# States and rotation ahead of attention, scans inside its steps

**Profile.** The page is one execution under the profiler, slowest core; times in us unless marked ns, Lnnn a source line. Parts: engine busy times, 40 slices in busy tenths (PEclk is TensorE's granted clock), DMA queues, the critical chain, the costliest instruction groups (busy, mean ns, idle before and its releaser), DMA issues. The chain is left out here.

```text
span 1061.6 us, 20298 instructions; the slowest of 8 cores (1050.0 to 1061.6 us)
## 1 busy us (share of the span) xinstructions
PE 873.0 (82%) x7400; PEld 488.9 (46%) x7400; DVE 541.9 (51%) x967; ACT 370.5 (35%) x590; POOL 351.9 (33%) x303
## 2 busy tenths in 40 slices
PE   1557786588788777565869999999999999999997
PEld 1234443334434435433436665445556445666543
DVE  7989795455856837637312232542223363223255
ACT  5556336344456457244241231211122112113120
POOL 2589121380272361451400023431005142002243
PEclk9968897678779889787879999999999999999999
DMA  9773707921804404107569994219865315866021
GB/s 239 170 169 84 139 21 156 183 43 79 200 21 147 113 26 144 63 26 228 154 139 238 236 201 81 80 59 205 156 101 92 72 74 140 157 101 100 6 75 80
DMA packets 52592, 127.30 MB, mean 120 GB/s; under 512 B 9360, under 2 KB 25488, under 8 KB 52496
## 3 DMA queue, kind: packets, MB, share of 16 engines
q0 software_dynamic: 16592, 45.91, 27.7%
q1 hardware_dynamic: 35904, 80.09, 22.8%
HBM read 143.10 MB, written 30.10 MB: 163 GB/s over the span
## 5 line engine op out<-in xcount | busy, mean ns | idle before, releaser
L1914 PE MATMUL BIG<-d_hT,d_wgu 128*128 128x256 bf16 (+1 forms) x1376 | 233.0, 328 | 6.7 <-DVE d_actT L2017 6.7
L1914 PEld LDWEIGHTS BIG<-d_hT,d_wgu 128*128 128x128 bf16 x1376 | 135.4, 98 | 97.3 <-issue 8.0
L1926 PE MATMUL d_down<-d_wdn,d_actT 128*128 128x512 bf16 x792 | 171.4, 379 | 0.0
L2017 DVE TENSOR_TENSOR d_actT<-BIG,d_sgq 128x512 bf16<-128x512 f32 (+1 forms) x88 | 49.0, 558 | 169.7 <-PE BIG L1914 157.4
L1926 PEld LDWEIGHTS d_down<-d_wdn,d_actT 128*128 128x128 bf16 x792 | 77.5, 98 | 92.8
L1914 PE MATMUL ACC<-d_hT,d_wgu 128*128 128x256 bf16 (+1 forms) x688 | 118.0, 325 | 0.5 <-DVE d_actT L2017 0.5
L2042 POOL DMA_DIRECT2D d_wgu<-w_gate_up x62 | 33.0, 533 | 255.7 <-PE BIG L1914 167.3
L1945 ACT ACTIVATE d_sgq<-BIG 128x512 bf16<-128x512 f32 (+1 forms) x88 | 43.0, 490 | 169.1 <-PE BIG L1914 161.5
L580 PE MATMUL ACC<-tT,w_inb 128*128 128x512 bf16 (+1 forms) x288 | 80.2, 437 | 22.1 <-ACT tT L960 8.0
L1914 PEld LDWEIGHTS ACC<-d_hT,d_wgu 128*128 128x128 bf16 x688 | 67.2, 98 | 44.8 <-issue 1.0
L562 PE MATMUL TP<-identb,xb 128*128 128x128 bf16 x416 | 39.8, 258 | 57.3 <-ACT xb L931 38.4
(11 more groups left out here) (208 smaller groups left out, 1306.9 us busy)
## 6 DMA issues: line engine op xcount, KB each, us to landing
d_wgu<-w_gate_up POOLq DMA_DIRECT2D x66, 512.0 KB, 7.1
z_sc<-xr SPq DMA_DIRECT2D x18, 512.0 KB, 4.7
d_r1q<-z_sc SPq DMA_DIRECT2D x18, 512.0 KB, 12.5
xt<-xprev SPq DMA_DIRECT2D x16, 512.0 KB, 9.2
xt<-xmain SPq DMA_DIRECT2D x16, 512.0 KB, 7.0
xr<-xmain SPq DMA_DIRECT2D x16, 512.0 KB, 11.6
y_main<-d_yo SPq DMA_DIRECT2D x16, 512.0 KB, 2.6
wdn_bf<-w_down POOLq DMA_DIRECT2D x11, 512.0 KB, 11.5
```

The source lines that it names most:

```text
L1914: ins = pe.matmul(gu_bank(u, g)[:, 0:cn], lhsT=wgu[b][:, kt, g * 128:(g + 1) * 128], rhs=hT[p % 2][:, kt, c0:c0 + cn], start=kt == 0, stop ...
L1926: ins = pe.matmul(dnb[h][:], lhsT=actT[:, j, n * 128:(n + 1) * 128], rhs=wdn[:, j, h * 512:(h + 1) * 512], start=j == 0, stop=j == NJ - 1)
L2017: dv.tensor_tensor(out=actT[:, j, c0:c0 + cn], in0=gu_bank(u, 1)[:, 0:cn], in1=sgq[u % 2][:, 0:cn], op=ALU.mult).then_inc(am, 1)
```

**Old kernel.**

| what | value |
|---|---|
| median of 3 runs | 1066.15 us (1065.46 to 1066.35) |
| the profiled execution | 1063.18 us |
| span of its slowest core | 1061.6 us |
| TensorE matmul busy | 873.0 us (82%) |
| VectorE busy | 541.9 us (51%) |
| ScalarE busy | 370.5 us (35%) |
| GpSimd busy | 351.9 us (33%) |

**Reference program.**

```python
x = layer_norm(x)
q, k, v, u = split(x @ w_in)
a, new_k, new_v = window_attention(q, k, v)   # own chunk of 64 + 2 before, with sinks
# state-space mixer: complex diagonal recurrence over positions
h[t] = A_bar * h[t-1] + B_bar @ u[t]
y = Re(C @ h) + d_skip * u
y = gelu(y); s = y * sigmoid(y @ w_glu + b_glu)
mix = concat(a, s) @ w_out
h = layer_norm(alpha * x + mix)
y = layer_norm(alpha * h + (silu(h @ w_gate) * (h @ w_up)) @ w_down)
# also returned: the last 128 rows of k and v, the last states
```

**Modification.**

`states` of a strip now stands ahead of its attention, and `rotate` ahead of the first scores; the sums of the rotation, the scans and the turning are spread over the four attention steps. `hTb` is gone: the transposed h goes through `tT` as x does. The u projection of the next strip follows attention, and a q group of it stands behind each `ssm_out` tile; the groups k and v stand beside the gated product. In strip 8 the states, rotation and scan go into its attention, and the feed-forward's early products and the transposes of strip 7 stand between its `ssm_out` tiles. GpSimd's clearing of `PT` for strip 8 and the normalization roots move earlier, and so do the load of `hT0` and of the first gate weights; the first cache rows are stored behind the stacking of u. The core of the diff (order of the banks, waits and ScalarE's order follow it):

```diff
                 def rotate(s):
-                    if s > NPREV + 1:
-                        dv.wait_ge(hT_o, 16 * (s - NPREV - 1))
+                    if s > NPREV:
+                        dv.wait_ge(cat_d, 4 * (s - NPREV))
...
+                def rotate_sums(s):
...
                 def attention(s):
                     if s == NPREV:
                         proj(s + 1, FILL[0])
+                    else:
+                        states(s)
+                        mix(s - 1, 0)
+                        if s > NPREV + 1:
+                            transposes("h", s - 2, (0, 1))
                     scores(s, 0, 0)
                     scores(s, 0, 1)
                     for m in range(4):
-                        if s > NPREV:
-                            mix(s - 1, m)
+                        if s > NPREV and m < 3:
+                            mix(s - 1, m + 1)
...
                 for s in range(NPREV + 1, NSTRIP):
                     attention(s)
-                    states(s, (0,))
...
+                        proj(s + 1, U_GROUPS)
+                    if s < SAMP:
+                        for ct in range(4):
+                            ssm_out(s, (ct,))
+                            proj(s + 1, (4 + ct,))
                         kv_out(s + 1, kvo_first(s + 1))
-                        proj(s + 1, Q_GROUPS + KV_GROUPS)
+                        for half in range(2):
+                            proj(s + 1, BESIDE_GLU[half])
+                            glu(s, half)
+                        proj(s + 1, BESIDE_GLU[2])
                         kv_out(s + 1, kvo_last(s + 1))
...
+                ssm_out(SAMP, (0, 1))
+                ffn_early(0, 0)
+                ssm_out(SAMP, (2,))
+                transposes("h", SAMP - 1, (0, 1))
+                ssm_out(SAMP, (3,))
+                transposes("h", SAMP - 1, (2, 3))
+                ffn_early(0, 1)
+                glu(SAMP, 0)
                 ffn_early(1, 0)
+                glu(SAMP, 1)
                 ffn_early(1, 1)
...
-                for s in range(NPREV + 1, NSTRIP):
+                for s in range(NPREV + 1, SAMP):
+                    rotate(s)
+                    z1(s - 1, 0)
+                    rotate_sums(s)
                     for m in range(4):
-                        if s > NPREV:
-                            z1(s - 1, m)
-                        if m < TILES[s]:
-                            norm(s, m)
-                        if s > NPREV and m % 2 == 1:
-                            ln1_stats(s - 1, m - 1)
-                    if s > NPREV:
-                        ln1_means(s - 1)
-                    if s < SAMP:
-                        rotate(s)
-                        for half in range(2):
-                            scan_half(half)
-                            turn_half(s, half)
-                        carry(s)
-                    else:
-                        states_samp()
-                    y_skip(s)
+                        if m < 3:
+                            z1(s - 1, m + 1)
+                        norm(s, m)
+                        if m % 2 == 0:
+                            scan_half(m // 2)
+                        if m >= 2:
+                            ln1_stats(s - 1, 2 * m - 4)
+                        if m == 3:
+                            ln1_means(s - 1)
+                        if m % 2 == 1:
+                            turn_half(s, m // 2)
+                    carry(s)
                     if s + 2 < NSTRIP:
                         ln0_stats(s + 2)
+                    y_skip(s)
                     cat_ssm(s)
```

More of the change, by code:

```diff
@@ L75, in proj_groups @@
     return [("u", c) for c in range(4)]
-U_GROUPS, Q_GROUPS, KV_GROUPS = [0, 1, 2, 3], [4, 5, 6, 7], [8, 9]
+U_GROUPS = [0, 1, 2, 3]
+BESIDE_GLU = ((), (8,), (9,))
 def kvo_first(s):
@@ L100 @@
     ACC_SEQ += [(("pv", 4, _m, kv), "dve") for kv in range(2)]
-ACC_SEQ += [(("ssm", 4, c), "dve") for c in range(4)]
-ACC_SEQ += [(("proj", 5, n), "act") for n in (4, 5)] + [(("glu", 4, c), "act") for c in (0, 1)]
-ACC_SEQ += [(("proj", 5, 6), "act")] + [(("glu", 4, c), "act") for c in (2, 3)] + [(("proj", 5, 7), "act")]
+for _c in range(4):
+    ACC_SEQ += [(("ssm", 4, _c), "dve"), (("proj", 5, 4 + _c), "act")]
+ACC_SEQ += [(("glu", 4, c), "act") for c in range(4)]
 for _s in range(5, NSTRIP):
+    ACC_SEQ += [(("mix", _s - 1, 0, h), "dve") for h in range(2)]
     for _m in range(4):
-        if _s > 4:
-            ACC_SEQ += [(("mix", _s - 1, _m, h), "dve") for h in range(2)]
+        if _m < 3:
+            ACC_SEQ += [(("mix", _s - 1, _m + 1, h), "dve") for h in range(2)]
         if _m < TILES[_s]:
@@ L110 @@
     if _s + 1 < NSTRIP:
+        ACC_SEQ += [(("proj", _s + 1, n), "act") for n in U_GROUPS]
+    for _c in range(4):
+        ACC_SEQ += [(("ssm", _s, _c), "dve")]
+        if _s + 1 < NSTRIP:
+            ACC_SEQ += [(("proj", _s + 1, 4 + _c), "act")]
+    if _s + 1 < NSTRIP:
         ACC_SEQ += [(k, "act") for k in kvo_first(_s + 1)]
[L112 to L115, removed]
     for _h in range(2):
         if _s + 1 < NSTRIP:
-            ACC_SEQ += [(("proj", _s + 1, U_GROUPS[1 + _h]), "act")]
+            ACC_SEQ += [(("proj", _s + 1, n), "act") for n in BESIDE_GLU[_h]]
         ACC_SEQ += [(("glu", _s, c), "act") for c in (2 * _h, 2 * _h + 1)]
     if _s + 1 < NSTRIP:
-        ACC_SEQ += [(("proj", _s + 1, U_GROUPS[3]), "act")]
+        ACC_SEQ += [(("proj", _s + 1, n), "act") for n in BESIDE_GLU[2]]
+        ACC_SEQ += [(k, "act") for k in kvo_last(_s + 1)]
 ACC_SEQ += [(("mix", SAMP, _m, h), "dve") for _m in range(2) for h in range(2)]
@@ L387, in wait_acc_free, with last_proj @@
             eng.wait_ge(acc_act if ACC_ENG[n] == "act" else acc_dve, ACC_FREE[n])
+        def last_proj(s):
+            if s >= NPREV + 2:
+                return (kvo_last(s) or [("proj", s, 9)])[0]
+            return ("proj", s, {NPREV - 1: 5, NPREV: 9, NPREV + 1: 7}.get(s, 3))
         def pv_key(P):
@@ L461, in store_hT @@
                     c0 = row0(s) * 128
-                    sp.dma_start(out=dr["hT"][:, :, c0:c0 + WID[s]], in_=h_turned(s)[:, :, 0:WID[s]]).then_inc(hT_o, 16)
+                    sp.dma_start(out=dr["hT"][:, :, c0:c0 + WID[s]], in_=tT[:, :, 0:WID[s]]).then_inc(hT_o, 16)
                 def store_z1(s):
@@ L505, in _ @@
                         store_hT(s - 2)
+                    if s == SAMP:
+                        sp.wait_ge(s_mm, NSTRIP - NPREV)
+                        sp.wait_ge(hT_o, 32)
+                        for k in range(KT):
+                            sp.dma_start(out=hT0[:, k, :], in_=dr["hT"][:, k, 0:NTOK // 3]).then_inc(h_in[k], 16)
                     if s > NPREV:
@@ L521, in _ @@
                     if s == SAMP - 1:
+                        store_cache_rows(0)
                         store_cache_rows(1)
                 store_hT(SAMP - 1)
[L524 to L527, removed]
                 sp.wait_ge(h_fin, 1)
@@ L744, in attn_tr, with ssm_out @@
                     ins.then_inc(tp_mm, 1)
-                def ssm_out(s):
+                def ssm_out(s, cts=range(4)):
                     W, nch = WID[s], WID[s] // T
-                    for ct in range(4):
+                    for ct in cts:
                         bank = take_acc(("ssm", s, ct))
@@ L818, in attention @@
                     for m in range(4):
-                        if s > NPREV:
-                            mix(s - 1, m)
-                        elif m > 0:
+                        if s > NPREV and m < 3:
+                            mix(s - 1, m + 1)
+                        elif s == NPREV and m > 0:
                             proj(s + 1, FILL[m])
@@ L829, in attention @@
                             attn_tr(s, m - 1)
-                        if s > NPREV + 1 and m < 2:
-                            transposes("h", s - 2, (2 * m, 2 * m + 1))
+                        if s > NPREV + 1 and m == 1:
+                            transposes("h", s - 2, (2, 3))
                         if m == TILES[s] - 1 and s in (NPREV, SAMP):
@@ L836, in attention @@
                     if NPREV < s < SAMP:
-                        transposes("x", s + 1, (1, 2))
+                        transposes("x", s + 1, (1, 2, 3))
+                        attn_tr(s, 3)
                 pe.wait_ge(id_in, 16)
@@ L885, in _ @@
                 attention(NPREV)
-                ssm_out(NPREV)
-                proj(5, (4, 5))
+                for ct in range(4):
+                    ssm_out(NPREV, (ct,))
+                    proj(5, (4 + ct,))
                 glu(NPREV, 0)
-                proj(5, (6,))
                 glu(NPREV, 1)
-                proj(5, (7,))
                 for s in range(NPREV + 1, NSTRIP):
                     attention(s)
-                    states(s, (0,))
                     if s + 1 < NSTRIP:
[L896 to L899, removed]
+                        proj(s + 1, U_GROUPS)
+                    if s < SAMP:
```

(106 more changed lines are left out.)

33 lines of the change are left out of this document (7 added, 26 removed).

**After the run.** Run time went down by 0.95%.

The changed kernel takes 1054.58 us (1053.94 to 1055.91), the kernel before 1065.81 us beside it: a ratio of 0.9905, 95% interval 0.989 to 0.992, or 11.2 us. The forecast was 26 us: the direction came true, the size did not. A change of 1% is less than the 2% from which it is counted as faster; the forecast had given "the same" a chance of 0.05. The times of kernels in this text are medians of fast executions; those in which the cores of a die ran at a lower granted clock and took 1139 to 1172 us are left out.

A forecast was written before the change was run, and what follows sets the result against it. TensorE was taken to pace the touched stretch, 190 to 545 us. Savings of 23 us (strips four to seven) and 15 (strip eight), less 12 of new waits, gave 26: 1066 to 1040 us, between 1025 and 1059.

The forecast's parts named there:

- 12 of 14.2 for y: State-space output, strips four to seven: of 14.2 us waiting until VectorE's y evictions freed a bank, 12 would go.
- 5.1 for the turned states: State-space output, strips four to seven: the whole 5.1 us wait for the turned states would go.
- 6 of 15.8 without a recorded reason: State-space output, strips four to seven: projections between tiles may hide part of 15.8 us of unexplained waits; estimate 6 us.
- the last term: State-space output, strips four to seven: the 6 us taken off the 15.8 us of waits for nothing the profile shows.
- the three named waits: Strip eight: 7.5 us for normalized rows, 6.2 for exponentials, 3.8 for states; 15 us expected to stay gone.
- 2 us for each of three rotations: Before the scores, three strips: rotation products take 4.7 us, a mixing tile covers part, 2 us lost each.
- 2 us for each of three strips of later normalization: Attention: the fuller VectorE queue delays its normalization by another 2 us per strip; 12 us of losses with the rotation.
- The strongest way to the other side: Strips five to seven: each attention step loses 4 us, rotation wholly exposed; 62 us eat 38, 1090 us; slower 0.11.

**Why the direction was right and the size wrong.**

The kernel became 11.2 us faster (ratio 0.9905, 0.989 to 0.992), not 26, because the new order made nearly as many waits as it removed: summed over the tables of waits of all eight cores, strips 4 to 7 and strip 8, by what waited for what, about 55 us of TensorE's waiting per core went and 41 came. The largest part of the gain that a run shows is from the projections that stand between the tiles of the state-space output: with that interleaving alone undone the kernel took 1060.4 us, 1.0033 of the kernel before beside it, while the changed kernel took 0.9936 of the kernel before beside it; nothing of the gain is left. The gain is 5.9 us in the mean of the eight cores, and 6 to 7 us where the pair was measured again later, so that the shortfall is if anything larger than the first number says.

**The waits that the change removes.** The prediction took off 23 us in strips 4 to 7: 12 of 14.2 for y, 5.1 for the turned states, 6 of 15.8 without a recorded reason. In the mean of the cores the wait for y fell from 13.4 to 5.6 us, the one for the turned states from 6.2 to 0, the one without a reason from 19.3 to 7.1. The sum, 26, was larger than the 23 of the forecast, by the last term, which had been put down at half its size; y, put down at 12, gave 7.8. That the two errors nearly cancelled was luck. Part of the reason given was wrong too: the interleaving was to hide the y evictions as well. With it undone, y costs less, 1.9 us instead of 7.3, and the waits without a reason come back, 22.6 us instead of 9.9. What y still cost, 4.2 us in strip 5, was the input statistics of the strip after next, put ahead of the y evictions in VectorE's queue: with the evictions put ahead of them again, and two other operations moved, it is 0. The prediction read the diff past that line.

**Strip 8.** The prediction took off 17.5 us and let 15 stay gone. In the mean of the cores the three named waits fell from 14.9 to 1.2 us, but the strip is 5.4 us shorter, not 15, and 1.6 of these are its block states, which now stand ahead of the mixing tile at which the strips are cut. The state-space output now waits 5.9 us for the last residual addition, which VectorE does behind the recurrence of strip 8, and 1.5 us more without a reason. The forecast struck the old waits and did not ask what the same tile waits for next.

**The waits that the change adds: the step that failed.** The prediction allowed 12 us: 2 us for each of three rotations and 2 us for each of three strips of later normalization. These two came out near it, 5.8 and 7.4 us. What failed is that the list ended there. The measured new waits are 41 us: beside those two, 5.9 in strip 8, 5.5 for the GELU, 3.4 for the copies of transposed rows, 2.2 for sigmoids, and smaller ones. Waits that the forecast did not list also went, such as 5.6 us for residual additions; without them the gain would have been smaller still. They do not add up to time one for one: with the wait of the normalization alone taken away (8.5 us to 0.6) the kernel kept its ratio, 0.9934 against 0.9936, since the projections of u then waited 4.4 us more for ScalarE; and taking away those of the GELU as well (4.6 us to 0) in a kernel with three more moves, at a ratio of 0.9885, left it within that ratio's interval, at 0.9865.

**Where the loss is largest.** All of the strips became shorter but strip 5, which went from 72.0 to 82.0 us in the mean of the cores. It has no transposes of h ahead of its scores, as strips 6 and 7 have, and VectorE comes to its rotation late. On the slowest core its last gated product ended at 226.3 us, and the rotation's first product began at 229.8, because the means of a later strip's input normalization stood between. The gap is 3.4 to 3.5 us on seven cores and 8.5 on one. With only these means moved behind the rotation it is 0.6 us on all eight, the wait of the scores 0.3 us, and strip 5 took 73.9 us; on the same chip, with the means left ahead of the rotation and another move made, it took 79.2, at a wait of 3.7. Of these 5.3 us, 3.0 are TensorE's waits; the rest is its own work, which ran at a granted clock of 0.92 instead of 0.89.

The two operations that make those means, 128x2 elements each, need roots that GpSimd forms, and VectorE stands still until they come. The slowest core of the changed kernel, measured again:

```profile
227.26 0.16 DVE L1220 SCALAR_TENSOR_TENSOR nmr<-mv,rstd 128x2 f32<-128x2 f32 x1 [0.36 <-POOL rstd L1684]
228.30 0.87 DVE L1220 SCALAR_TENSOR_TENSOR nmr<-mv,rstd 128x2 f32<-128x2 f32 x1 [0.88 <-POOL rstd L1684]
229.09 1.28 DVE L1346 COPY M<-Hc 128x16 f32<-128x16 f32 x2
```

On the core with the gap of 8.5 us the first of these waits alone took 5.5. And the operations are slow there: beside GpSimd's work the second took 3.05 us on two cores and 0.89 on the other six; with GpSimd's work not yet released the two took 0.23 us together. In the 3.05 us of the slowest core GpSimd issued two loads, to 227.3 us, and normalized two tiles:

```profile
227.37 2.37 POOL L1701 TENSOR_SCALAR xb<-xt,rstd,nmr 128x1024 bf16<-128x1024 f32 x2
```

The Trainium skill, "SBUF — State Buffer", section "Who interferes with whom", says that a VectorE instruction with two SBUF inputs contends with a GpSimd instruction that reads SBUF, and that contention is an exclusive lock. The trace agrees: `nmr` reads `mv` and `rstd`, its 3.05 us end within 0.1 us of the end of the two GpSimd operations (229.74 us). The first pair of products of the rotation, each with one operand from PSUM, took 2.34 us beside GpSimd's tiles and 2.35 with GpSimd idle.

**The clock.** Strip 5 showed a granted clock of 0.79 after and 0.88 before, and that was no part of the forecast. It explains part of the first chip's 82.0 us, not the loss. Of the 10.0 us more, 5.9 are waits and 4.1 the time in which TensorE did not wait. At 0.88, in a later measurement, strip 5 still took 79.0 us, and on the first chip's slowest cores it took 81.4 against 74.2 us at 0.76 and 0.77.

**How much of the shortfall is shown.** With rotation, fourth normalization and y evictions moved up in VectorE's queue, the same work took 1044.7 us, 12 to 13 us under the kernel before. That is 5.4 us under the changed kernel by ratios and 7.5 by medians of two chips; with the GELU moved as well, timed on the chip of the changed kernel, it is 7.5 and 8.2. So VectorE's order holds back 5 to 8 of the 15 us that were missing. The rest returned as other waits, for copies on ScalarE and without a recorded reason.

The waits without a recorded reason are tied to TensorE's instructions. Over all traces, 355 of 355 such waits of over 1 us in the state-space output end 1.1 to 2.2 us after a packet of the instruction queue landed, against 179 of 1995 of TensorE's other waits. They are long where the DMA engines are busy: beside those of over 3 us the mean DMA share is 0.73 in the kernel before and 0.74 without the interleaving, beside the shorter ones 0.32 and 0.14. So TensorE very likely waited for its next instructions, longest where the packet stood among other transfers; no run changed the queue or the transfers, so that this remains an inference. What stays open is why strip 7 kept its waits, 6.1 us with the projections between the tiles and 6.1 without, and what the 5.9 us wait in strip 8 would give back, which was not tried.

The strongest way to the other side, the four attention steps of strips 5 to 7 each 4 us longer, did not come: strips 6 and 7 were each more than 3 us shorter, and strip 5 was longer by 10.0 us, not by 16 or more.

**What to carry to other kernels.**

When a reordering removes a wait, ask at once what the same instruction waits for next, and cut the gain to that; here 55 us of waits removed were 11 us of time. When work moves up in a queue that is worked in order, read every line that stands ahead of it there, small ones too, and ask what each waits for: two 128x2 operations that waited for GpSimd made one strip 5 us longer. A wait without a recorded reason in a run of small matmuls is worth holding against the packets of the instruction queue; large matmuls between the tiles took most of these waits away in three of four strips.

**What the runs showed of the hardware.**

- Tiles of 96 small matmuls, back to back, stop in the middle for 1 to 7 us with nothing recorded to wait for; with a group of eight 128x512 matmuls between them, these waits are 3.8 instead of 16.5 us in strips 4 to 6, and 6.1 either way in strip 7. Every one of over 1 us ends 1.1 to 2.2 us after a packet of 16,384 bytes landed in the instruction queue q8. Each core's trace holds 62 of these packets, 1.02 MB. The Trainium skill, "Advanced Engine Details and Errata", section "ISA Cache", gives cache lines of 16 KB, or 256 instructions; the size of the packets agrees.
- The mixing tile of 16 matmuls of 128x512 took 4.36 us at a granted clock of 0.81 behind a wait of 2.4 us, and 5.67 us at 0.63 behind a wait of 4.2 us; in a later measurement it took 5.20 us at 0.69 behind a wait of 4.7 us, and the next one 3.63 at 1.00. The two longer idle stretches cost more than their length.
- A VectorE operation on 128x2 elements, with both inputs in SBUF, took up to 3.05 us beside GpSimd's work, and two of them took 0.23 us together without it.
